# A sorted-expert MoE block: nested round loops, a rearranged routing stretch, and w_ada's first two vectors read by rows

### What is the reference?

```python
mod = silu(c) @ w_ada + b_ada            # (1, 6*1024): sh1, sc1, g1, sh2, sc2, g2
h = rms_norm(x, norm1_g) * (1 + sc1) + sh1
x = x + g1 * hybrid_mixer(h, w_in, ...)  # projections, conv, indexer and attention, @ w_o
h = rms_norm(x, norm2_g) * (1 + sc2) + sh2
# routed_moe(h): 32 experts, top 4, D_FF = 1024
logits = h @ w_router + b_router
top_val, top_idx = lax.top_k(logits, 4); gates = softmax(top_val)
for e in experts:                        # tokens that chose e
    gu = xb @ w_gate_up[e] + b_gate_up[e]
    x_glu = minimum(gu[:, :1024], 7); x_lin = clip(gu[:, 1024:], -7, 7)
    y = (x_glu * sigmoid(1.702 * x_glu) * (x_lin + 1)) @ w_down[e] + b_down[e]
    out[tokens] += y * gate
x = x + g2 * out
```

### What does the change do?

Three places are edited together.

- `rounds` replaces the flat loop of eight conditions in each turn, on TensorE, VectorE and ScalarE, by three nested loops of two, each with a condition of its own.
- The first 2048 columns of w_ada are loaded as eight blocks of 128 whole rows (8 KB a row) and summed over k into one bank, with column group b in partitions 32b to 32b + 31; four matmuls turn it instead of sixteen. The split of b_gate_up into bf16 parts goes from GpSimd, on three copies loaded, to VectorE, on one. The first projection job takes k in the order in which hT is written.
- In the routing stretch the last w_o job is split in two pieces of columns, the square sums are taken by pieces, the router's logits are computed with the weights stationary in four groups of 32 columns and then turned and summed, the expert mask comes from `match_replace`, the parts of h are made on VectorE and ScalarE by halves, and gates are computed after the order is known to be routed.

```diff
@@ the nested rounds @@
+        def rounds(eng, count, body):
+            with eng.Fori(0, 2) as h:
+                with eng.If(count > h * (MOST // 2 * SLOTS)):
+                    with eng.Fori(0, 2) as q:
+                        lo = eng.snap(h * (MOST // 2 * SLOTS) + q * (MOST // 4 * SLOTS))
+                        with eng.If(count > lo):
+                            with eng.Fori(0, 2) as r:
+                                at = eng.snap(lo + r * SLOTS)
+                                with eng.If(count > at):
+                                    body(at)
...
                 count = pe.value_load(counts[0:1, bass.ds(turn, 1)])
-                with pe.Fori(0, MOST) as p:
-                    with pe.If(count > p * SLOTS):
-                        one_pass(first, group)
+                rounds(pe, count, lambda at: one_pass(first, group))
...
@@ w_ada by rows @@
+                if kind == "ada" and n < 4:
+                    for odd, done in enumerate((landed[i], ada_odd[n])):
+                        k = 2 * n + odd
+                        sp.dma_start(ring[:, i, odd * 4 * BANK:(odd + 1) * 4 * BANK],
+                                     w_ada[0, k * P:(k + 1) * P, 0:4 * BANK]).then_inc(done, 16)
+                    continue
...
-            for b in range(4):
-                wait_landed(pe, ("ada", b))
-                if b == 3:
-                    pe.wait_ge(ada_row_out, 1)
-                for k in range(KC):
-
-                    g = 32 * (k % 4)
-                    ins = pe.matmul(ps[g:g + 32, 4 + b % 3, :], silu_c[:, k:k + 1].broadcast_to([P, 32]),
-                                    slot(("ada", b))[:, k * BANK:(k + 1) * BANK], start=(k < 4), stop=(k >= 4),
...
-            keep_clock(6, 4)
-            turn_row(3)
-            keep_clock(6, 4)
-            pe.wait_ge(hT_dve, 4)
-            pe.wait_ge(hT_act, 4)
+            for k in range(KC):
+                pe.wait_ge(ada_odd[k // 2] if k % 2 else landed[k // 2], 16)
+                w = ring[:, k // 2, (k % 2) * 4 * BANK:(k % 2 + 1) * 4 * BANK]
+                for b in range(4):
+
+                    ins = pe.matmul(ps[32 * b:32 * b + 32, 4, :], silu_c[:, k:k + 1].broadcast_to([P, 32]),
+                                    w[:, b * BANK:(b + 1) * BANK], start=(k == 0), stop=(k == KC - 1),
+                                    skip_group_check=True)
+                if k % 2:
+                    ins.then_inc(ada_row_done, 1)
+                if k < KC - 1:
+                    keep_clock(6, 2)
+
+            pe.wait_ge(ada_row_out, 1)
+            for k in range(4):
+                ins = pe.matmul(ps[:, 7, 64 + 4 * k:68 + 4 * k], ada_rows[:, k * P:(k + 1) * P],
+                                ident[:].rearrange("p (b r) -> p r b", r=32)[:, 0, :], start=True, stop=True)
+            ins.then_inc(mod_summed, 1)
+            keep_clock(6, 3)
...
@@ GpSimd: one load of b_gate_up, its split now on VectorE (bias_step), and no parts of h @@
-            for r in range(3):
-                pool.dma_start(bias_raw[32 * r:32 * r + 32, :], b_gate_up[0]).then_inc(gu_bias_in, 16)
...
+            pool.wait_ge(ada_row_done, 3)
+            pool.dma_start(bias_raw, b_gate_up[0]).then_inc(gu_bias_in, 16)
...
-            for i in range(NT):
-                pool.wait_ge(part0, i + 1)
-                pool.wait_ge(h2_T, 2 * i + 2)
-                pool.tensor_tensor(h2[:, i, :], h2[:, i, :], part[0][:, i, :], ALU.subtract).then_inc(rest0, 1)
...
@@ the routing stretch, VectorE @@
             def route(i):
-
+                logits = ps[:, AUX + i, 0:EXPERTS]
                 dve.wait_ge(router_done, i + 1)
+                step(dve.max(top[:, i, :], logits))
+                step(dve.tensor_copy(top_four[:, 0:ROUTE], top[:, i, 0:ROUTE]))
+                step(dve.match_replace(lr[:, i, :], top_four, logits, TAKEN))
+                dve.tensor_scalar(m_b[:, i, :], lr[:, i, :], (NEG + TAKEN) / 2, None, ALU.is_lt).then_inc(mask_b_ready, 1)
+                dve.wait_ge(mask_b_ready, i + 1)
...
-                step(dve.max_index(idx8[:, i, :], rt[:, 8 * i:8 * i + 8], lr[:, i, :]))
-                step(dve.tensor_copy(idxf[:, i, :], idx8[:, i, 0:ROUTE]))
-                step(dve.tensor_tensor(hit[:, i], iota[:, 0:EXPERTS].unsqueeze(1).broadcast_to([P, ROUTE, EXPERTS]),
-                                       idxf[:, i, :].unsqueeze(2).broadcast_to([P, ROUTE, EXPERTS]), ALU.is_equal))
-                step(dve.tensor_reduce(mask[:, i, :], hit[:, i].rearrange("p k e -> p e k"), AX_X, ALU.add))
...
+            dve.wait_ge(job_done, JOB["wo3"] + 1)
+            residual(4, 1, fourth, ps[:, 2, 0:T])
             norm2_rows(1)
-            route(0)
-            h2T_copy(1)
+            rest(1, low, 2, 3)
+            h2T_copy(h2T[1], 3, 4, 4, h2T_second)
+            rest(1, high, 3, 4)
+            third_part(1, low, 2)
             route(1)
-
+            third_part(1, high, 3)
...
@@ the routing stretch, TensorE @@
+                    ins = pe.matmul(ps[g:g + EXPERTS, AUX + i, 2 * P:3 * P], wr[:, k, :], h2T[i][:, k, :], start=(k < 4),
+                                    stop=(k >= 4), skip_group_check=True)
...
             turn_h2(0)
-            job("wo3")
...
+            for k in range(KC):
+                ins = wo3_part(BANK, 4 + JOB["wo3"] % 2, k)
+            ins.then_inc(wo3_half, 1)
...
+            split_logits(0)
+            for k in range(KC):
+                ins = wo3_part(BANK + T, 2, k)
+                if k == 2:
+                    sum_logits(0)
+            finish(ins)
             job("mod10")
             job("mod11")
-            keep_clock(YB, 4)
-            router(0)
+            keep_clock(1, 1)
             turn_h2(1)
-            keep_clock(YB, 3)
-            router(1)
...
+            keep_clock(1, 1)
+            clear_sums(1)
+            split_logits(1)
+            sum_logits(1)
...
```

More of the change, by code:

```diff
@@ L227, in hybrid_block @@
         ada_steps = sem("ada_steps")
-        group_row_ready = sem("group_row_ready")
+        ada_odd = [sem(f"ada_odd{s}") for s in range(4)]
         bias_T_out = sem("bias_T_out")
@@ L466, in _ @@
                                pattern=[[1, P]], channel_multiplier=-1).then_inc(consts, 1)
-            for r in range(3):
+            for r in range(4):
                 pool.affine_select(out=pick[:], in_=pick[:], compare_op=ALU.not_equal, fill=1.0, base=-32 * r,
@@ L473, in _ @@
             pool.wait_ge(xT_done, 1)
-            for r in range(3):
-                pool.dma_start(bias_raw[32 * r:32 * r + 32, :], b_gate_up[0]).then_inc(gu_bias_in, 16)
[L476 to L488, removed]
+            pool.wait_ge(ada_row_done, 3)
+            pool.dma_start(bias_raw, b_gate_up[0]).then_inc(gu_bias_in, 16)
+            pool.wait_ge(bias_steps, 6)
             pool.wait_ge(pv_done, UNITS)
             pool.tensor_copy(bias3, bias_parts).then_inc(bias_moved, 1)
-            for i in range(NT):
-                pool.wait_ge(part0, i + 1)
-                pool.wait_ge(h2_T, 2 * i + 2)
-                pool.tensor_tensor(h2[:, i, :], h2[:, i, :], part[0][:, i, :], ALU.subtract).then_inc(rest0, 1)
[L497 to L502, removed]
             pool.wait_ge(down_bias_in, 16)
@@ L657, in _, with square_sum @@
[L657 to L666, removed]
+            act.activation(rstd[:, 0:1], ones[:, 0:1], ACT.Sqrt)
+            act.wait_ge(bias_moved, 1)
+            def square_sum(n, i, cols):
+                act.wait_ge(x1_ready, n + 1)
+                act.activation(squares[:, 0:cols.stop - cols.start], xs[:, i, cols], ACT.Square,
+                               accum_out=square_sums[:, n:n + 1]).then_inc(sumsq2, 1)
+                act.wait_ge(sumsq2, n + 1)
@@ new lines, in first_part, with second_part, copy_logits @@
+            def first_part(i, cols, ready):
+                act.wait_ge(h2_ready, ready)
+                act.activation(part[0][i][:, cols], h2[:, i, cols], ACT.Copy).then_inc(part0, 1)
+            def second_part(i, cols, n):
+                act.wait_ge(rest0, n)
+                act.activation(part[1][i][:, cols], h2[:, i, cols], ACT.Copy).then_inc(part1, 1)
+            def copy_logits(i):
+                act.wait_ge(logits_split, i + 1)
+                act.activation(logit_parts, ps[:, AUX + i, 2 * P:3 * P], ACT.Identity, bias=br_column[:])\
+                   .then_inc(logits_copied, 1)
@@ new lines, in _ @@
+            whole, low, high = slice(0, D), slice(0, BANK), slice(BANK, D)
+            square_sum(0, 0, low)
+            square_sum(1, 0, high)
+            root(0, 1)
+            first_part(0, whole, 2)
+            h2T_copy(h2T[0], 1, 4, 2, h2T_second)
+            square_sum(2, 1, low)
+            second_part(0, whole, 1)
+            act.wait_ge(small_in, 48)
+            copy_logits(0)
+            square_sum(3, 1, slice(BANK, BANK + T))
+            square_sum(4, 1, slice(BANK + T, D))
@@ L690, in _ @@
             evacuate_gather(1)
```

(144 more changed lines are left out.)

211 lines of the change are left out of this document (94 added, 117 removed).

### Where does the old version spend its time?

One profiled execution on the slowest core, in us unless ns is written; L12 is line 12 of the kernel. 1 busy time (PEld: TensorE's weight loads), 2 busy tenths in 40 slices (PEclk: granted clock), 3 DMA queues, 4 the chain that ended last, 5 costly groups with the idle time before them and its releaser, 6 DMA issues.

```text
span 1276.8 us, 29985 instructions
## 1 busy us (share of the span) xinstructions
PE 1039.0 (81%) x11034; PEld 527.7 (41%) x11035; DVE 293.9 (23%) x798; ACT 205.9 (16%) x382; POOL 40.1 (3%) x33
## 2 busy tenths in 40 slices
PE   3899999988888888888786967778877787878675
PEld 1547887744433434333333423233333333323331
DVE  0173854454111111111111111111111111111011
ACT  2112152032111111111101111010110111111001
POOL 2600000011000000000000000000000000000000
PEclk8799999997998989898888979898888989879787
DMA  9964766785599797999999999999999999999996
GB/s 313 377 219 156 281 228 232 283 328 188 222 374 414 295 418 312 419 418 419 417 418 418 418 418 418 417 417 417 417 417 417 419 418 418 418 418 419 418 416 245
DMA packets 100893, 462.69 MB, mean 362 GB/s; under 512 B 8138, under 2 KB 10230, under 8 KB 68002
## 3 DMA queue, kind: packets, MB, share of 16 engines
q1 hardware_dynamic: 98656, 460.15, 89.7%
q10 hardware_dynamic: 2066, 1.38, 0.4%
q0 software_dynamic: 144, 0.79, 0.3%
HBM read 461.24 MB, written 1.05 MB: 362 GB/s over the span
## 4 chain that ended last, share of the span: by engine, by line
PE 55%; DMA 19%; SPq 15%; issue 9%; DVE 1%; ACT 1%; ACTq 0%; DVEq 0%
PE ps L1434 20%; DMA places<-in_w_down 17%; PE ps L1127 11%; SPq L440 10%; PE ps L1457 9%; PE ps L1203 3%; SPq L432 3%; PE ps L1401 3%; PE ps L1410 2%; PE ps L1233 2%; DMA places<-in_w_ada 2%; PE ps L1429 1%; ACT work L700 1%; PE ps L1442 1%; SPq L386 1%
## 5 line engine op out<-in xcount | busy, mean ns | idle before, releaser
L1434 PE MATMUL ps<-places,featT 128*32 128x512 f32 x3136 | 411.9, 682 | 5.9 <-DMA places<-in_w_gate_up 5.8
L1434 PEld LDWEIGHTS ps<-places,featT 128*32 128x32 f32 x3136 | 113.6, 125 | 272.6 <-issue 252.3
L1457 PE MATMUL ps<-places,work 128*32 128x256 f32 x3136 | 188.0, 387 | 36.7 <-DMA places<-in_w_down 24.2
L1429 PE MATMUL ps<-work,a_row 96*32 96x512 bf16 x196 | 26.6, 527 | 148.8 <-issue 146.9
L1457 PEld LDWEIGHTS ps<-places,work 128*32 128x32 f32 x3136 | 95.3, 111 | 115.5 <-DMA places<-in_w_down 35.7
L697 ACT ACTIVATE featT<-featT 128x256 f32<-128x256 f32 x49 | 20.4, 417 | 633.1 <-DVE featT L1078 633.1
L1127 PE MATMUL ps<-featT,places 128*128 128x256 f32 x480 | 109.6, 387 | 3.1 <-DVE featT L784 3.1
L1127 PEld LDWEIGHTS ps<-featT,places 128*128 128x128 f32 x480 | 91.8, 194 | 18.4 <-DVE featT L784 4.0
L1078 DVE TENSOR_SCALAR featT<-ps 128x256 f32<-128x256 f32 x49 | 20.8, 424 | 300.1 <-PE ps L1434 300.1
L1089 DVE TENSOR_TENSOR sh_row<-ps,g_row 128x256 f32<-128x256 f32 x49 | 20.8, 424 | 280.2 <-PE ps L1457 280.2
L697 ACT ACT_TABLE_LOAD x49 | 62.9, 1283 | 119.4 <-issue 118.8
(11 more groups left out here) (217 smaller groups left out, 646.0 us busy)
## 6 DMA issues: line engine op xcount, KB each, us to landing
places<-in_w_gate_up SPq DMA_DIRECT2D x256, 1024.0 KB, 19.2
places<-in_w_down SPq DMA_DIRECT2D x127, 1024.0 KB, 21.8
places<-in_w_ada SPq DMA_DIRECT2D x12, 2048.0 KB, 10.8
places<-in_w_in SPq DMA_DIRECT2D x10, 2048.0 KB, 11.2
places<-in_w_o SPq DMA_DIRECT2D x2, 2048.0 KB, 11.1
places<-in_w_conv_out SPq DMA_DIRECT2D x1, 2048.0 KB, 8.8
places<-in_w_attn_out SPq DMA_DIRECT2D x1, 2048.0 KB, 8.0
places<-in_w_in SPq DMA_DIRECT2D x1, 1296.0 KB, 22.0
```

The source lines that it names most:

```text
L1429: pe.matmul(gu_part(g), pick_e[0:96, :], rows3[:, :, columns(g)], start=True, stop=False, skip_group_check=True)
L1434: ins = pe.matmul(gu_part(g), xg[:, k, :], w[:, :, columns(g)], start=False, stop=(k == KC - 1), skip_group_check=True)
L1457: ins = pe.matmul(ps[group_rows(g), YB, 0:COLS], actT[:, at:at + SLOTS], w[:, c % 2, columns(g)], start=(c == 0), stop=(c == KC - 1), skip ...
```

### How fast was the old version?

| what | value |
|---|---|
| time, median of 3 (lowest to highest) | 1269.69 us (1268.93 to 1275.04) |
| the profiled execution's own time / its span | 1278.58 us / 1276.8 us |
| PE busy / DVE busy / ACT busy / POOL busy | 81% / 23% / 16% / 3% |
| moved by DMA, mean rate over the span | 462.69 MB, 362 GB/s |
| DMA rate in most slices of the last 55% of the span | 417 to 419 GB/s |
| chain that ended last, by engine | PE 55%, DMA 19%, SPq 15%, issue 9%, DVE 1%, ACT 1% |
| "issue" in the chain at 1264.34 us, after the last expert | 4.77 us |

### What happened to the run time?

Change in run time: -2.4%.

The kernel after took 1242.82 us (median of 4, 1239.72 to 1245.14) beside 1272.37 us for the kernel before: a ratio of 0.9757, 95% interval 0.9716 to 0.9799 (ratios and intervals are worked out from the single runs; the two medians alone give 0.9768). A second set of runs gave 1240.59 beside 1270.15 us, a ratio of 0.9759 (0.9724 to 0.9793). The forecast was 1242 us. The profiled execution of the kernel after took 1239.72 us (span 1238.0) and that of the kernel before 1278.58, so the two traces differ by 38.8 us in span where the medians differ by 29.6; some 9 us of what the traces show is scatter of single executions.

What follows compares the result with a forecast made beforehand. Before about 500 us TensorE's path was taken to bound the kernel, afterwards the weight stream at about 418 GB/s. Savings of 9 + 8 + 9 + 2 = 28 us gave 1242 us, range 1229 to 1256.

Steps and rivals of the forecast that it cites:

- What bounds the kernel: Whole kernel: before 500 us each microsecond saved on TensorE's path counts; later savings in turns are lost, except behind the last load.
- The front: From the last w_ada block's multiplication to the first projection, 12.7 us: fewer matmuls and copies take 9 us off.
- GpSimd's share in the front: Before the first projection: the 2.32 us of a 128x8 operation beside a busy GpSimd go too.
- The routing stretch: From w_o's end to the first expert's matmuls, 24.7 us: adding up similar operations gives about 16 us, so 8 off.
- The rounds: Gaps between expert turns: fewer skipped conditions, 0.77 us each, save about 9 us before 500 us and 2 behind the last expert.
- The way to the other side: Nested loops: unhidden entries of 2.3 us add 30 us before 500 us, ending about 1283 us; slower by over 0.5%: 0.03.

Runs made afterwards that it cites:

- Without the fillers: The kernel after without the 17 small matmuls, their result read by nobody, between the w_ada blocks and behind the turn of their sum: 1243.20 us, ratio 0.9787.

### Why was the prediction right on the whole, and which of its terms were not?

The main cause of the measured 29.6 us (1272.4 to 1242.8) is that TensorE reaches the first expert about 21 us sooner. With the old routing stretch put back alone the kernel took 13.4 us more (1254.0 against 1240.6 us on the same chip), with the old front put back alone 11.1 us more (1251.7), and with the flat loop put back alone 8 to 10 us more (1250.7 against 1242.8 and 1240.6). The first two moved the first expert by 11.8 and 8.9 us. The three add to 32 to 35 us, 3 to 5 more than the whole; the single runs of one kernel lie 2 to 8 us apart, so no share is known to better than a few microseconds.

- **What bounds the kernel.** The prediction split the time at 500 us: before it the weight stream pauses for TensorE, so a microsecond saved there moves the end by one; behind it the stream runs at 418 GB/s, and savings are lost. This held. In the two traces the last pause ends at about 457 us instead of 493 (worked out from the DMA rate in windows of 5 us), some 36 us sooner; the gap behind the last expert is 2.5 us shorter; and the span is 38.8 us shorter, which is about the sum of the two. The rate behind the last pause is 418 GB/s in both kernels. Between single changes the rule is looser: where the first expert moved by 8.9 and 11.8 us on one chip, the time moved by 11.1 and 13.4. It holds to 2 or 3 us only. One reason may be that moved turns also meet another granted clock, which costs 1.7 us each time that 64 matmuls take 8.56 us instead of 6.87.
- **The front, 9 us forecast, 11 to 12 measured.** The term counted only the chain behind the last block of w_ada, 12.7 us in the trace of the kernel before. That trace was an unlucky one: in two other executions with the same front code the chain took 8.6 and 9.0 us. It takes 4.4 us in the kernel after, so the chain gives some 4 us and not 9, and the term came near the measured time by luck. What it left out is that the last block is multiplied some 4 us sooner (28.66 us against 33.19 and 33.23). Its landing was held up by three loads of b_gate_up: beside them DMA moved 298 GB/s in 20 to 30 us, and 404 without them, with w_ada by rows in both. In the kernel before with the nested rounds, that load reduced to one and moved, with its split on VectorE, let the block land at 29.3 instead of 33.1 us and started the first expert 6.6 us sooner; w_ada by rows, with the first job's order of k, started it 1.0 us sooner, and 3.6 us on top of the other. So at the first expert the part of the front that the prediction mentioned only for GpSimd was the larger, and the rows that the change is named for the smaller. At the end of the kernel the two are 2.1 us apart, with intervals that overlap.
- **GpSimd's share in the front.** The prediction took the 2.32 us of a 128x8 operation as a cost of the busy GpSimd. The slow form shows in three traces with the old b_gate_up split (2.32, 1.54 and 2.35 us) and is 0.17 us in every one without it, but once (in the kernel after with the old front) also with it; so it goes, and is not the same in each execution.
- **The routing stretch, 8 us forecast, 13 measured.** This is the largest miss. The term took the new stretch, from the end of w_o to the first expert, as 16 us by adding up similar operations; it took 12.2, against 24.7 before. In the kernel after the first half's router product and choice of experts come before w_o ends, which the forecast had as one set of index operations fewer, and GpSimd's steps are gone, as forecast. The rest is shorter than in the old stretch, where the granted clock was 0.64 and GpSimd busy 8.6 us: two index operations had taken 4.0 us beside GpSimd and took 0.46 without it, and the second half's router product took 3.62 us at the granted clock of 0.50, where the first half's took 1.86 at the full one and the new form takes 0.75. The prediction gives only the sum of 16 us, so which of these it had too long stays open; and no run took the stretch's parts one by one, so the division is read from the traces and not shown.
- **The rounds, 9 us in the turns and 2 behind the last expert forecast, 6 to 10 measured in all.** The mechanism was right: one-pass gaps went from 5.33 to 3.57 us and three-pass gaps from 3.79 to 2.69, where the prediction had 2.1 and 1.3 us less. Five turns (up to 468 us in the trace) took 177.9 us instead of 185.6 with the flat loop, and the last gap fell from 4.87 to 2.26 us. That is 10.3 us in the traces; the medians moved by 8 to 10 us in this kernel, depending on the set of runs that is compared, and by 6.2 in the kernel before. The step that was too large is the saving by gap, 1.8 and 1.1 us where 2.1 and 1.3 were forecast. Why the kernel before gained less in its medians than its traces have is not settled.
- **The way to the other side**, dearer entry into the nested loops, did not come: between passes within a turn the traces show 0 to 0.4 us more, not 2.3 (and 0.9 us once, where a pass waited 0.56 us for its weights).

So the total of 1242 us came out by terms that erred in opposite directions: front and routing stretch 7 us too small, the rounds 1 to 5 us too large. It was a right mechanism with terms of the right order, not a sum to that precision.

The Trainium skill's "Advanced Engine Details and Errata", section "Control Flow Timing", has about 108 ns for a compare-and-branch. No row here shows a single branch; the traces have 0.77 us, (5.33 - 3.79) / 2, for each skipped pass of the flat loop, seven times that. So such a loop is to be costed by the measured gap and not by one branch for each pass.

### What carries over to other kernels?

When a stage is paced by a stream of weights, find the last pause of the stream; whatever is saved on the engine path before it counts, wherever it lies, and what is saved behind it is lost until the last load has landed (2.6 us of gap were saved there). When a chain waits for a transfer, look at what else is moved in the same microseconds: a small load repeated three times held up 8 MB by 3.8 us. And when you cost a rearranged stretch from the old one's durations, first ask which of them are long only because of the clock or of a neighbour engine. A second occurrence of the same operation can tell, as here 1.84 and 2.17 us against 0.17 and 0.29.

### What did the runs show that was not expected?

- The same front took 46.49 us in one execution, 41.82 in another and 42.24 in a third to reach the first projection, with a granted clock of 0.71, 0.91 and 1.00 in 40 to 60 us. A single trace of before is no base for a term of a few microseconds.
- Without the fillers the clock fell (the first job took 10.03 us instead of 7.17) but the time hardly moved (1243.2 us): the shorter chain and the wait for weights took up a part of it.
- Three loads of b_gate_up, 0.79 MB together and each into 32 partitions, brought the whole core's rate from 404 to 298 GB/s over 10 us with w_ada by rows, and from 384 to 322 with w_ada by column blocks. They took 3.2 us of the 16 DMA engines' time, where 0.79 MB at 387 GB/s, the rate of the stream before them, is 2.0 us.
